# One half tile of the last layer norm on ScalarE and GpSimd instead of VectorE

## The diff under test

For the first token tile alone the norm is written out anew. Columns 0 to 511 keep their two passes on VectorE. For columns 512 to 1023 VectorE makes one more 128x1 value, -mean/std; ScalarE then computes x/std - mean/std in one pass, and GpSimd multiplies by the weight row and adds the bias row in two passes. The store of that half waits for GpSimd. The second token tile is as before.

```diff
+        self.s_lnp = sem("s_x_half_normed_pool")
...
     def last_norm(self):
+
+        A, V, G, mv = self.A, self.V, self.G, self.mv
+        nb, x1 = self.sm(1), self.X[:, 0, 512:1024]
         for t in range(NT):
-            self.act_root(self.mv[:, t, 1:2])
+            self.act_root(mv[:, t, 1:2])
             for h in range(2):
                 self.dve_add_half(2 * t + h, ALPHA)
-            self.dve_ln_tile(t)
+            if t:
+                self.dve_ln_tile(t)
+                continue
+            mean, std, x0 = mv[:, 0, 0:1], mv[:, 0, 1:2], self.X[:, 0, 0:512]
+            self.v1(V.bn_aggr(mv[:, 0, :], self.st[:, 0, :, :]))
+            self.dve_var(std, 1.0, LN_EPS)
+            for r in range(2):
+                V.wait_ge(*self.s_rows[r].last())
+            self.v1(V.scalar_tensor_tensor(x0, x0, mean, self.rowsb[:, 0, 0:512], ALU.subtract, ALU.mult))
+            V.wait_ge(*self.s_std.next("V"))
+            self.v1(V.reciprocal(std, std))
+            self.done(V, V.scalar_tensor_tensor(nb, mean, -1.0, std, ALU.mult, ALU.mult), self.s_rstd)
+            self.done(V, V.scalar_tensor_tensor(x0, x0, std, self.rowsb[:, 1, 0:512], ALU.mult, ALU.add), self.s_ln)
+            A.wait_ge(*self.s_rstd.last())
+            self.done(A, A.activation(x1, x1, ACT.Identity, scale=std, bias=nb), self.s_xa)
+            for r in range(2):
+                G.wait_ge(*self.s_rows[r].last())
+            G.wait_ge(*self.s_xa.last())
+            self.g1(G.tensor_tensor(x1, x1, self.rowsb[:, 0, 512:1024], ALU.mult))
+            self.done(G, G.tensor_tensor(x1, x1, self.rowsb[:, 1, 512:1024], ALU.add), self.s_lnp)
 
     def store(self):
         S, X = self.S, self.X
         for i in range(4):
             t, c = i // 2, slice(512 * (i % 2), 512 * (i % 2) + 512)
-            S.wait_ge(*self.s_ln.at(12 + i + 1))
+
+            S.wait_ge(*(self.s_lnp.at(1) if i == 1 else self.s_ln.at(12 + (1, None, 2, 3)[i])))
             S.dma_start(self.out[0, t * P:(t + 1) * P, c], X[:, t, c]).then_inc(*self.s_out.inc(16))
```

## The program it belongs to

```python
def second_block(x, ...):
    alpha = (2 * DEPTH_2) ** 0.25
    for l in range(DEPTH_2):
        ...
        x = layer_norm(alpha * x + y, ln_g[l, 0], ln_b[l, 0])
        y = conv_ffn(x, ffn_w_up[l], ffn_conv_w[l], ffn_conv_b[l], ffn_w_down[l])
        x = layer_norm(alpha * x + y, ln_g[l, 1], ln_b[l, 1])
    return x
```

## The kernel as it stood

| | |
|---|---|
| time, median of 3 runs | 1280.64 us (1278.01 to 1282.25) |
| the profiled execution | 1281.37 us, span 1280.0 us |
| busy share: PE, DVE, ACT, POOL | 96%, 70%, 48%, 8% |
| last 8.7 us (1271.3 to 1280.0), busy: PE, DVE, ACT, POOL | 0.00, 6.25, 0.20, 0.00 us |
| ScalarE, a 128x512 cast, mean | 620 ns |
| a store of a quarter of the output (256 KB), issue to landing, median | 2.0 us |

### One profiled run, no edit

The page is one execution under the profiler, slowest core; times in us unless marked ns, Lnnn a source line. Parts: engine busy times, 40 slices in busy tenths (PEclk is TensorE's granted clock), DMA queues, the critical chain, the costliest instruction groups (busy, mean ns, idle before and its releaser), DMA issues. The chain is left out here.

```text
span 1280.0 us, 21187 instructions
## 1 busy us (share of the span) xinstructions
PE 1233.7 (96%) x8528; PEld 1138.0 (89%) x8528; DVE 900.6 (70%) x1266; ACT 608.4 (48%) x917; POOL 107.9 (8%) x148
## 2 busy tenths in 40 slices
PE   7999999989999999999989999999998999999997
PEld 5888888988999999899988999999986899999996
DVE  5977996665767888845668766667665589666677
ACT  2242223453655666634555546555414464655552
POOL 3893000003000000010000000000200000000000
PEclk9999999989999999999999999999999799999999
DMA  9553444525735666625325356667346104555561
GB/s 274 167 150 113 132 136 151 191 73 182 237 102 187 210 229 216 212 68 154 103 75 196 127 174 228 218 203 196 99 141 201 34 1 165 184 179 197 179 212 38
DMA packets 178734, 202.76 MB, mean 158 GB/s; under 512 B 21884, under 2 KB 163163, under 8 KB 178636
## 3 DMA queue, kind: packets, MB, share of 16 engines
q1 hardware_dynamic: 175083, 191.49, 47.2%
q0 software_dynamic: 3184, 9.77, 2.5%
q10 hardware_dynamic: 369, 0.13, 0.1%
HBM read 200.30 MB, written 1.08 MB: 157 GB/s over the span
## 5 line engine op out<-in xcount | busy, mean ns | idle before, releaser
L1474 DVE TENSOR_TENSOR w_parts<-raw,w_parts 128x1024 fp32r<-128x1024 f32 (+1 forms) x242 | 294.8, 1218 | 137.7 <-ACT w_parts L1463 132.6
L1757 PEld LDWEIGHTS ps<-hT_parts,w_parts 128*128 128x128 f32 x2880 | 349.1, 192 | 1.9
L1757 PE MATMUL ps<-hT_parts,w_parts 128*128 128x256 f32 x2880 | 350.8, 283 | 0.0
L1463 ACT CAST w_parts<-raw 128x1024 fp32r<-128x1024 f32 (+1 forms) x242 | 252.9, 1045 | 172.0 <-PE ps L1757 70.6
L1776 PE MATMUL ps<-w_parts,gT_parts 128*128 128x512 f32 x720 | 169.5, 391 | 0.8 <-DVE w_parts L1474 0.8
L1776 PEld LDWEIGHTS ps<-w_parts,gT_parts 128*128 128x128 f32 x720 | 133.6, 188 | 28.1 <-DVE w_parts L1474 1.0
L1527 PE MATMUL ps<-hT_parts,w_parts 128*128 128x256 f32 x816 | 101.8, 285 | 2.0 <-DVE w_parts L1474 1.4
L1527 PEld LDWEIGHTS ps<-hT_parts,w_parts 128*128 128x128 f32 x816 | 99.5, 193 | 2.7 <-DVE w_parts L1474 1.7
L477 PE MATMUL ps<-hT,ring 128*128 128x256 f32 x448 | 100.3, 384 | 1.2 <-DVE hT L320 1.2
L477 PEld LDWEIGHTS ps<-hT,ring 128*128 128x128 f32 x448 | 85.7, 193 | 14.4 <-issue 1.6
L1881 DVE SCALAR_TENSOR_TENSOR arena_late<-ps,vecT,arena_late 128x255 f32<-128x255 f32 (+1 forms) x176 | 84.8, 482 | 11.0 <-ACT arena_late L1831 4.8
(11 more groups left out here) (413 smaller groups left out, 1573.4 us busy)
## 6 DMA issues: line engine op xcount, KB each, us to landing
raw<-in_ffn_w_up SPq DMA_DIRECT2D x44, 1024.0 KB, 5.1
raw<-in_f_w_up SPq DMA_DIRECT2D x22, 1024.0 KB, 5.4
raw<-in_ffn_w_down SPq DMA_DIRECT2D x22, 1024.0 KB, 5.0
ring<-in_w_in SPq DMA_DIRECT2D x18, 1024.0 KB, 5.7
raw<-in_ev_w_in SPq DMA_DIRECT2D x15, 1024.0 KB, 5.4
raw<-in_f_w_down SPq DMA_DIRECT2D x11, 1024.0 KB, 4.9
ring<-in_x_wkv SPq DMA_DIRECT2D x8, 1024.0 KB, 5.5
ring<-in_w_out SPq DMA_DIRECT2D x4, 1024.0 KB, 8.2
```

The lines of the kernel that those rows point to most:

```text
L1463: self.done(A, A.copy(high[:, c], self.raw[:, u % RAW, c]), self.s_hi)
L1474: self.done(V, V.tensor_tensor(low[:, c], self.raw[:, u % RAW, c], high[:, c].bitcast(F32), ALU.subtract), self.s_lo)
L1757: mm = T.matmul(self.ps[:, b, m * 256:m * 256 + 256], w[:, kk, m * P:(m + 1) * P], x[:, kk, :], start=kk == 0 and q == 0, stop=kk == KD - ...
```

## A guess before measuring

The prediction took VectorE to bound the kernel's end. Two passes off VectorE, less one added 128x1 operation, free 1.38 us, cut to 1.24 us by the third bank: 1280.64 - 1.24 = 1279.4 us, range 1276.9 to 1282.0 us.

## On the chip

The edit hardly moved the run time (-0.17%).

| | before | changed |
|---|---|---|
| median of 20 runs | 1281.72 us | 1278.83 us |
| lowest and highest | 1277.8, 1283.53 us | 1276.44, 1282.58 us |
| the profiled execution, its span | 1281.37, 1280.0 us | 1279.69, 1278.3 us |

The ratio of the times is 0.9983 with a 95% interval of 0.9975 to 0.9991: the changed kernel is faster, by 2.2 us of 1281 (1.2 to 3.2 us; the two medians by themselves lie 2.9 us apart). That is a real but small gain, within 0.3%.

What follows compares the result with a forecast made beforehand.

Steps and rivals of the forecast that it cites:

- The cap by the third bank: Second tile's first add: VectorE, free 1.38 us earlier near 1269.9 us, waits for the third bank until 1270.02 us; gain 1.24 us.
- The moved work is free: First tile's second half: ScalarE's pass and GpSimd's two of 1.27 us each end near 1272.4 us, adding nothing to the path.
- ScalarE's pass: On the first tile's second half: some 0.62 us from 1269.1 us, over near 1269.75 us.
- The store of the moved half: Store of the first tile's second half: still goes ahead of the third store.
- No hold between GpSimd and VectorE: Second tile, 1270.0 to 1272.9 us: VectorE has one SBUF input at most, next pass with two near 1273.35 us; no hold.
- The prediction's price of about 0.8 us: Second tile: what a hold of VectorE would eat were GpSimd's passes 2.12 us each.
- The 2.12 us row: Worst GpSimd pass in the profile rows, 2.12 us, against 1.27 us in the nearest row the forecast used.
- The slower outcome: GpSimd holds every VectorE operation for its 2.5 us: a loss of about 1.3 us, 1281.9 us; slower by over 0.3%: 0.04.
- The size of the whole: Whole kernel: 1280.64 - 1.24 = 1279.4 us; chance of staying within 0.3% 0.90, faster by over 0.3% 0.06.

## Afterwards

### Why the prediction was right, and where its terms were off

**The cause.** The changed kernel measured 1278.83 us against 1281.72 us (ratio 0.9983, 0.9975 to 0.9991), and the gain that the traces show is 1.24 us at the very end. Two VectorE passes of 0.75 us on the first token tile were moved to ScalarE and GpSimd, out of the way of the second tile, and the second tile's first add moved from 8.32 to 7.07 us after T, the start of the twelve matmuls that finish the first tile's banks. From there to the end nothing changed in length, and the last pass ended 13.71 us after T where it had been 14.95 us.

**The cap by the third bank: right.** The prediction said that VectorE would be free 1.38 us earlier, would then wait for the third PSUM bank, and so gain only 1.24 us. Measured: a wait of 0.17 us on TensorE and a gain of 1.24 us. With every pass of 512 columns of the first tile's norm left out VectorE stood idle for 1.54 us at this place, and the end stayed at 13.71 us after T. Once VectorE waits for the bank here, taking more work off it in front of that wait is worth nothing.

**The moved work is free: right.** The prediction let ScalarE's pass and GpSimd's two passes run beside VectorE at no cost. With those three left out of the changed kernel, and VectorE's work kept, the end was again 13.71 us after T. The store of the moved half, which waits for GpSimd, went ahead of the third as forecast: GpSimd was done at 9.83 us after T, and VectorE's first finished half of the second tile came at 12.13 us.

**ScalarE's pass: a small miss.** The prediction took 0.62 us from a cast of the same size; the pass took 0.82 us. It has two 128x1 operands, scale and bias, which the cast has not. The trace before had the price: an ACTIVATE of 128x1024 took 1.06 us without such an operand and 1.15 us with one. The Trainium skill's page "ScalarE: Activation LUTs", section "What ACT_TABLE_LOAD costs", gives an activation 186 ns and 0.833 ns a column, and 93 ns more for each such operand; an estimate from that page is 0.80 us, and this trace's 0.82 us agrees. No run took an operand away from this pass. The miss of 0.20 us cost no time, since GpSimd still had some left, but it makes up about half of the 0.38 us by which the margin told below fell short.

**No hold between GpSimd and VectorE: right here, with a thinner margin than forecast.** The prediction expected GpSimd to hold VectorE's operations with two inputs in SBUF, and not those with one that stand in this stretch. In the changed kernel VectorE's adds and statistics beside GpSimd kept 0.69 us. GpSimd ended 9.83 us after T, and VectorE's next pass with two inputs in SBUF began at 10.40 us: a margin of 0.57 us, where the prediction's times give 0.95 us (1273.35 less 1272.4). With GpSimd's passes made twice, VectorE's two passes beside them took 1.32 and 1.43 us for 0.75 us, and the end came 14.97 us after T: 1.26 us lost, the whole gain. The prediction's price of about 0.8 us was for GpSimd passes of 2.12 us each, a case that no run had; the one measured had GpSimd busy until 12.85 us after T. The 2.12 us row was itself very likely a held one: in that trace a VectorE operation with two inputs in SBUF ran from 63.13 to 65.09 us, over the first 1.00 us of that GpSimd pass, and the same form took 1.27 us earlier. The Trainium skill, page "SBUF — State Buffer", section "Who interferes with whom", says that VectorE's second SBUF input and GpSimd's reads use one shared interface, which one holds for its whole instruction while the other is blocked. The trace agrees for the operations of this stretch, and it shows that either side can be the one that waits (GpSimd's pass took 1.59 us for 1.26 us); the held VectorE pass ended 0.54 us after GpSimd's, less than its own 0.75 us. The count of inputs isn't the whole rule, though: early in the kernel before, a VectorE TENSOR_SCALAR of 256 columns with one tensor input in SBUF took 1.88 us beside a GpSimd pass, against 0.41 us elsewhere. The prediction didn't look at this case; no operation of the kind stands in the last stretch but one of 128x1, which kept 0.15 us.

**The slower outcome: it did not come.** The prediction's strongest way to a slower kernel was that GpSimd holds every VectorE operation, 1281.9 us. In the changed kernel no VectorE operation behind GpSimd's start was longer than before.

**The size of the whole.** 1.24 us of 1280.64 is a ratio of 0.9990; measured were 0.9983, with the forecast just inside the interval. That the forecast of 1279.4 us lies only 0.6 us from 1278.83 us is partly luck: it started from a median of three runs, 1280.64 us, where twenty gave 1281.72 us, and this low start made up for most of what the gain exceeded 1.24 us by. Nothing in the last stretch accounts for the excess over 1.24 us. In six traces whose code ahead of T does the same work, T lay anywhere between 1259.87 and 1265.14 us, and over 97 runs the time fell by 1.03 us for each 0.001 of granted clock; at equal clock the changed kernel is 1.13 us (±0.51) ahead of the one before. The kernel before with only the new semaphore and the new 128x1 column reserved gave a ratio of 0.9999 (0.9987 to 1.0011), which favours no effect but can't exclude one of 1 us. That the excess is the clock of those runs is thus likely and not shown.

### What to carry to other kernels

Before work is taken off an engine, look up when its next input is ready: the gain ends where that input arrives, here at 1.24 us of the 1.38 us freed. Work moved to GpSimd was free beside VectorE's adds from PSUM, statistics and 128x1 operations, and not beside its passes with two inputs in SBUF, nor, early in this program, beside a TENSOR_SCALAR with one. So look each VectorE form up in the trace, and measure the distance to the next one that is held (0.57 us here; the same two GpSimd passes once more, which overran it, cost 1.26 us). For effects of a thousandth compare distances from a common landmark in the traces, since the whole time of the kernel before moved by over 5 us from run to run.

### What the hardware showed that was not expected

- VectorE and GpSimd held each other in turns: VectorE passes of 0.75 us took 1.32 and 1.43 us and a GpSimd pass of 1.26 us took 1.59 us, while the joining of the statistics, the 128x1 operation and the reciprocal between them kept 0.21, 0.15 and 0.16 us.
- One input in SBUF does not always keep VectorE free of GpSimd: a TENSOR_SCALAR of 256 columns took 1.88 us beside a GpSimd pass of 128x1024, against 0.41 us elsewhere.
- The end of the program repeats to 0.01 us from the landmark on (13.71 us in three traces, 14.95 and 14.96 us in two), while the 1260 us ahead of it differ by up to 5.3 us over six traces.
- A change of 0.001 in the mean granted clock goes with 1.03 us of this program, 0.08%.
